# Tokens on the partitions in a two-layer attention and gMLP trunk: q and y transposed by DMA, outputs a step later

## The chip, the cores and the metric

The kernel runs on the 8 cores of one Trainium2 chip. Each core computes a quarter of one of the two sequences, with a halo of 256 tokens on each side, and no core talks to another. The metric is the time in microseconds (us) of the slowest core. Of the three runs of the kernel before, the lowest was 649.05, the highest 651.03 and the median 650.15.

## The reference

```python
for l in range(2):                                    # D_MODEL 1024, SEQ 8192, BATCH 2
    shift, scale, gate = split(silu(c) @ w_ada[l] + b_ada[l])
    h = rms(x) * norm_gain[l] * (1 + scale) + shift
    q, k, v, g_attn, u, v_gm, g_gm = split(h @ w_in[l])   # 512,128,128,512,512,512,512
    q, k = rms(q) * q_gain[l], rms(k) * k_gain[l]     # per head of 64; 8 q heads, 2 kv heads
    # 128-token blocks: each query block sees three key blocks, |distance| <= 128
    p = softmax([q k^T / 8 - slope * dist, sink])[..., :-1]
    attn = p @ v
    sv = einsum('gts,bcsge->bctge', w_s[l], rms(v_gm)) + b_s[l]   # 8 groups, 128-token chunks
    y = concat(attn * silu(g_attn), u * sv * silu(g_gm))          # 1024
    x = x + gate * (y @ w_out[l])
```

## The kernel before

**Work.** A core owns 16 blocks of 128 tokens and computes 20 in layer 0 and 18 in layer 1, so that the halo is there. Two neighbouring blocks form a unit (20 units) and 17 of these are pairs with attention, gMLP and output: pairs 0 to 8 in layer 0, 9 to 16 in layer 1. Units 0, 10 and 19 give only keys and values.

**Stages of a unit.** The DMA brings a block of x into `xres` (f32). ScalarE squares it (`square`) and makes the reciprocal root (`scale`), VectorE multiplies (`normed`, into `xr`), then the block is transposed: on TensorE (`turn`) for units 0 to 3, 11 and 12, by a DMA transpose from the SP queue for the others. VectorE applies adaLN (`modulate`), which gives `hT`: features on the partitions, 256 tokens.

**Projections.** `project` (L416) computes ga, gg, u and q with the weights stationary and the 256 tokens moving: the output has features on the partitions. A call does two groups of 128 features, 16 matmuls of 256 columns, and there are two calls of each section for a pair. `vgm` (L427) has the tokens stationary: 8 matmuls of 512 columns a block. `k_proj` and `v_proj` (L385, L402) run 1 to 3 units ahead. The norm of k and q is a matmul with a block-diagonal matrix of ones (L448 for q), a Ln and an Exp on ScalarE over 512 columns (L829, L832) and a multiplication on VectorE (`q_place`, L1146).

**Attention.** `score` (L463): for block i, key head kv and key block r, 2 matmuls of 256 columns with keys stationary (`Kz` holds keys in one half and distance constants in the other half of the partitions, which adds the slope term). `prob` (L840): Exp into `PT`, keys on the partitions, 4 heads x 128 queries in 512 columns. `weigh` (L479): 3 matmuls of 512 columns with v stationary; `Vaug` also has 64 columns of ones, so the denominator comes out on 64 partitions. `denominator` (L1159) adds the sink, ScalarE inverts by Ln and Exp (L847, L849), GpSimd multiplies by the gate (L1489), `attend` (L1171) multiplies into `yTa`.

**gMLP and output.** `gmlp`: a matmul for the bias (L436) and 8 of 128 columns with `vn` as 64-wide weights (L440). `mixed` multiplies by `ug` into `yTm`. `out` (L496): 8 matmuls of 512 columns for a block and a half of the features, y stationary. VectorE multiplies by the gate and adds to `xres` (L1183, L1186), SP stores it to `x1` or `out`, and loads the next x into the same slot.

**Order.** Every engine runs a list written out by hand. A `step(g)` does pair g, the q of pair g+1, keys and values of a unit ahead, and the outputs of block 1 of pair g−1. Pairs 0 and 1 are in `opening`, step 8 (layer change) in `eighth`, pair 16 in `last`. PSUM has 8 banks: 3 and 4 for scores, 5 and 6 for attention output, 0, 7, 1 and 2 (bA, bB, bC, bD) for all else; a group waits until its bank has been read. SP issues in order: stores, loads of x and DMA transposes (L1608). GpSimd issues in order: the weight loads, which cast f32 to bf16, and copies of keys.

## Time and profile before

| what | value |
|---|---|
| runs, lowest, median, highest | 649.05, 650.15, 651.03 us |
| span of the profiled execution, slowest core (core 2) | 652.0 us; the page has no other time of this execution |
| spans of the 8 cores | 644.0 to 652.0 us |
| TensorE busy | 593.8 us, 91% |
| VectorE, ScalarE, GpSimd busy | 430.8, 401.4, 130.3 us |
| DMA moved | 76.05 MB, 117 GB/s mean |
| x<-sb_xres, sb_xres<-x, each 512 KB | landed 4.4 and 4.0 us after issue (median) |

Busy time of TensorE has the pipeline's tail in it: a matmul of 512 columns shows as 379 ns, and they follow each other more closely than that. A step is the work of one pair, and the chain of waits shows where each begins.

### The profile page before, as it was taken

The page shows a single profiled execution, that of the slowest core. Times are in us where ns is not written, and L with a number is a line of the kernel's source. Part 1 is how long each engine was busy: PE and PEld are TensorE (multiplying, and loading weights), DVE is VectorE, ACT ScalarE, POOL GpSimd, SP SyncE. Part 2 cuts the span into 40 slices and gives each one's busy share as a digit, 9 for nine tenths or more (in the row PEclk, how much of TensorE's full clock was granted, in tenths as well). Part 3 has the DMA queues.
Part 4 walks back from the last instruction along what each step waited for, and adds up shares of the span by engine and source line. Part 5 has one row for each costly group of instructions (what it writes and reads, how often), then busy time and mean ns, then how long its engine had stood idle before and what let it go on. Part 6 is the DMA issues. An engine that isn't in the chain of part 4 may idle for free.

```text
span 652.0 us, 14165 instructions; the slowest of 8 cores (644.0 to 652.0 us)
## 1 busy us (share of the span) xinstructions
PE 593.8 (91%) x4760; PEld 418.5 (64%) x4829; DVE 430.8 (66%) x769; ACT 401.4 (62%) x762; POOL 130.3 (20%) x162
## 2 busy tenths in 40 slices
PE   0158899999999999999999989999999999999996
PEld 0047676576767677676767666767676767767662
DVE  0274465857767585858597856768585959494866
ACT  2123867557757475857676665757575858575661
POOL 6023100402231211111112313020202020212110
PEclk9997999999999999999999999999999999999999
DMA  8999998784699364323346958432314131301002
GB/s 147 207 201 164 202 197 158 141 196 80 145 185 182 82 116 114 106 76 87 82 115 120 209 111 142 150 113 42 113 48 109 50 92 72 95 35 52 20 16 97
DMA packets 45442, 76.05 MB, mean 117 GB/s; under 512 B 30516, under 2 KB 30644, under 8 KB 43452
## 3 DMA queue, kind: packets, MB, share of 16 engines
q0 software_dynamic: 6624, 31.98, 29.7%
q1 hardware_dynamic: 38748, 43.16, 22.9%
q8 instruction: 40, 0.66, 0.4%
q14 instruction: 30, 0.25, 0.1%
HBM read 79.07 MB, written 17.83 MB: 149 GB/s over the span
## 4 chain that ended last, share of the span: by engine, by line
PE 77%; DMA 10%; DVE 4%; issue 3%; ACT 2%; SPq 1%; POOL 0%; another core or an unknown queue 0%; DVEq 0%; ACTq 0%; POOLq 0%
PE ps L416 32%; PE ps L496 16%; PE ps L427 8%; PE ps L463 6%; PE ps L479 6%; DMA sb_xres<-xin 4%; DMA x<-sb_xres 2%; DMA sb_xres<-x 2%; PE ps L385 2%; PE ps L402 2%; DMA sb_WB<-ada 2%; PE ps L440 1%; PE ps L448 1%; PE ps L436 1%; DVE sb_hT L1081 1%
## 5 line engine op out<-in xcount | busy, mean ns | idle before, releaser
L416 PE MATMUL ps<-sb_hT,sb_WA 128*128 128x256 bf16 x1920 | 224.3, 274 | 3.3 <-ACT sb_sg L782 2.0
L416 PEld LDWEIGHTS ps<-sb_hT,sb_WA 128*128 128x128 bf16 x1920 | 187.8, 98 | 30.0 <-issue 4.5
L840 ACT ACTIVATE sb_PT<-ps 128x512 bf16<-128x512 f32 x204 | 115.0, 588 | 19.9 <-PE ps L463 19.6
L1477 POOL COPY sb_Kz<-sb_Kn 64x1536 bf16<-64x1536 bf16 (+1 forms) x40 | 56.5, 1412 | 218.6 <-DVE sb_Kn L1095 216.0
L1489 POOL TENSOR_TENSOR sb_rden<-sb_rden,sb_sg 128x512 f32<-128x512 f32 x34 | 39.2, 1154 | 209.8 <-ACT sb_rden L849 209.4
L463 PE MATMUL ps<-sb_Qz,sb_Kz 128*128 128x256 bf16 x408 | 70.1, 274 | 2.6 <-ACT sb_PT L840 2.4
L496 PE MATMUL ps<-sb_Wout,sb_yTm 128*128 128x512 bf16 x271 | 69.7, 379 | 0.0
L496 PE MATMUL ps<-sb_Wout,sb_yTa 128*128 128x512 bf16 x251 | 66.1, 382 | 2.8 <-DVE sb_yTa L1171 1.5
L427 PE MATMUL ps<-sb_WA,sb_hT 128*128 128x512 bf16 x260 | 63.5, 379 | 0.7
L1183 DVE TENSOR_TENSOR ps<-ps,sb_gate_bc 128x512 f32<-128x512 f32 x68 | 47.1, 693 | 20.5 <-PE ps L496 20.3
L1146 DVE SCALAR_TENSOR_TENSOR sb_Qz<-ps,sb_cols,sb_tq 64x512 bf16<-64x512 f32 x68 | 51.0, 749 | 8.5 <-ACT sb_tq L832 7.6
L1171 DVE TENSOR_TENSOR sb_yTa<-ps,sb_rden 64x512 bf16<-64x512 f32 x68 | 46.7, 687 | 14.2 <-POOL sb_rden L1489 13.4
L1113 DVE TENSOR_TENSOR sb_ug<-ps,sb_sgg 128x512 bf16<-128x512 f32 x34 | 23.4, 691 | 49.4 <-PE ps L416 49.3
L761 ACT ACTIVATE sb_xr<-sb_xres 128x1024 bf16<-128x1024 f32 x35 | 36.6, 1048 | 28.6 <-DMA sb_xres<-xin 23.7
L1120 DVE TENSOR_REDUCE sb_ssv<-sb_vsq 128x8 f32<-128x512 bf16 x34 | 23.3, 685 | 45.7 <-ACT sb_vsq L809 45.2
L479 PE MATMUL ps<-sb_PT,sb_Vaug 128*128 128x512 bf16 x177 | 50.9, 379 | 2.7 <-DVE sb_yTa L1171 1.0
L1186 DVE TENSOR_TENSOR sb_xres<-ps,sb_xres 128x512 f32<-128x512 f32 x68 | 47.1, 692 | 7.1
L463 PEld LDWEIGHTS ps<-sb_Qz,sb_Kz 128*128 128x128 bf16 x408 | 37.9, 98 | 20.7 <-issue 4.9
L1159 DVE TENSOR_TENSOR sb_rden<-ps,sb_es_sl 64x512 f32<-64x512 f32 x68 | 46.8, 689 | 6.5 <-PE ps L479 4.8
L496 PEld LDWEIGHTS ps<-sb_Wout,sb_yTm 128*128 128x128 bf16 x272 | 26.7, 98 | 32.5 <-issue 0.7
L427 PEld LDWEIGHTS ps<-sb_WA,sb_hT 128*128 128x128 bf16 x272 | 26.4, 98 | 27.7
L496 PEld LDWEIGHTS ps<-sb_Wout,sb_yTa 128*128 128x128 bf16 x272 | 26.4, 98 | 24.3 <-issue 3.6
(115 smaller groups left out, 729.1 us busy)
## 6 DMA issues: line engine op xcount, KB each, us to landing
x<-sb_xres SPq DMA_DIRECT2D x18, 512.0 KB, 4.4
sb_xres<-x SPq DMA_DIRECT2D x17, 512.0 KB, 4.0
out<-sb_xres SPq DMA_DIRECT2D x16, 512.0 KB, 2.6
sb_WB<-ada POOLq DMA_DIRECT2D x12, 512.0 KB, 11.7
sb_xres<-xin SPq DMA_DIRECT2D x12, 512.0 KB, 6.2
sb_Wout<-w_out POOLq DMA_DIRECT2D x4, 1024.0 KB, 38.2
sb_xres<-xin POOLq DMA_DIRECT2D x6, 512.0 KB, 59.2
sb_Wout<-ada POOLq DMA_DIRECT2D x4, 512.0 KB, 24.9
```

The costliest lines, as they stand in the source:

```text
L416: m = nc.tensor.matmul(pj[:, jj * 256:(jj + 1) * 256], lhsT=W[:, kc, c0:c0 + 128], rhs=H[:, kc, :], start=(kc == 0), stop=(kc == 7))
L427: m = nc.tensor.matmul(o[:], lhsT=H[:, kc, i * 128:(i + 1) * 128], rhs=W[:, kc, :], start=(kc == 0), stop=(kc == 7))
L463: m = nc.tensor.matmul(sc4[:, :, h * 64:(h + 1) * 64], lhsT=Kz[kv][:, 2 * r + h, kplace(n, j)], rhs=Qz[p.g % 2][kv][:, :, i * 128 + h * 64 ...
L479: m = nc.tensor.matmul(o[:], lhsT=Vaug[:, kslot(n, j), kv, :], rhs=PT[kv * 3 + r][:], start=(r == 0), stop=(r == 2))
L496: m = nc.tensor.matmul(o[:], lhsT=y, rhs=Wout[:, hf, c, :], start=(c == 0), stop=(c == 7))
L840: nc.scalar.activation(out=PT[kv * 3 + r][:], in_=ps[3 + t % 2][:], func=AF.Exp).then_inc(s_pt, 1)
L1146: x = nc.vector.scalar_tensor_tensor(out=Qz[p.g % 2][kv][half, 2 * jp:2 * jp + 2, :].rearrange("p a b -> p (a b)"), in0=ps[bk][half], scal ...
L1159: nc.vector.tensor_tensor(out=rden[o, :].rearrange("p (a b) -> p a b", a=4), in0=ps[5 + kv][d, :].rearrange("p (a b) -> p a b", a=4), in1= ...
L1171: x = nc.vector.tensor_tensor(out=yTa[i][h], in0=ps[5 + kv][h, :].rearrange("p (a b) -> p a b", a=4), in1=rden[h, :].rearrange("p (a b) -> ...
L1183: nc.vector.tensor_tensor(out=ps[bk][:], in0=ps[bk][:], in1=gate_bc[:, p.l, cols], op=ALU.mult).then_inc(s_om, 1)
L1186: nc.vector.tensor_tensor(out=xs, in0=ps[bk][:], in1=xs, op=ALU.add).then_inc(s_oa, 1)
L1477: nc.gpsimd.tensor_copy(out=Kz[kv][half, :, c:c + n.w], in_=bass.AP(tensor=v.tensor, offset=v.offset, ap=[list(v.ap[0]), [0, 6], list(v.ap ...
```

## The change

The tokens come to stand on the partitions in q, ga, gg and u too. What it does:

- `project` has the tokens stationary and 512 feature columns moving, 8 matmuls a block, and is used for ga, gg, u, vg and q.
- q: ScalarE squares, VectorE sums each head (`q_reduce`), ScalarE takes Ln and Exp of 8 columns, `q_norm` multiplies into `qx`, which already holds the slope constants, and a transpose makes `Qz` (8 heads x 256 queries). The gains of q and k are multiplied into one. The transpose is a DMA issued by SP, but on TensorE with a VectorE copy for pairs 0 and 1.
- `weigh` has the probabilities stationary and 65 columns of v moving (64 and a one): 12 matmuls for a block and key head. The denominator is one column for each head.
- The denominator is inverted by VectorE (`invert`), which also multiplies gate and reciprocal (`weight`), in place of ScalarE and GpSimd.
- `attend` and `mixed` write `y`, tokens on the partitions, and two DMA transposes a block (`y_turn`, one for each half) make `yT`. On TensorE: pair 0, and block 1 of the last pair.
- All four outputs of a pair are in the next step. `refill` follows one step later.
- gMLP: the bias by a table `hot`; 8 matmuls of 64 columns with `WsT` stationary.
- Units 11 and 12 are also transposed by DMA, `eighth` is gone, and unit 10 is normed as a whole. Unit 1 is modulated by ScalarE.
- The layer-1 sections gg, ga, vg, u go to the places of q, gg, ga, vg, and are loaded in steps 7 to 9; the ada pieces in steps 2, 4, 5 and 6, each behind the ga projection.

```diff
-        def project(p, sec, jp, bk, signal, freed):
+        def project(p, sec, i, bk, signal, freed):
...
+                m = nc.tensor.matmul(o[:], lhsT=H[:, kc, i * 128:(i + 1) * 128], rhs=W[:, kc, :],
+                                     start=(kc == 0), stop=(kc == 7))
...
         def gmlp(p, i, bk):
...
-                m = nc.tensor.matmul(o[h, (gr // 2) * 128:(gr // 2 + 1) * 128], lhsT=vn[i][:, gr * 64:(gr + 1) * 64],
-                                     rhs=WsT[:, p.l, gr, :], start=False, stop=(gr == 7), skip_group_check=True)
+                m = nc.tensor.matmul(o[:, e], lhsT=WsT[:, p.l, gr, :], rhs=vn[i][:, e], start=False, stop=(gr == 7),
...
         def weigh(p, i, kv):
-                m = nc.tensor.matmul(o[:], lhsT=Vaug[:, kslot(n, j), kv, :], rhs=PT[kv * 3 + r][:], start=(r == 0),
-                                     stop=(r == 2))
+            for a in range(4):
+                for r in range(3):
+                    n, j = keys(p, i, r)
+                    m = nc.tensor.matmul(o[:, a * 65:(a + 1) * 65], lhsT=PT[kv * 3 + r][:, a * 128:(a + 1) * 128],
+                                         rhs=Vaug[:, kslot(n, j), kv, 0:65], start=(r == 0), stop=(r == 2))
```

The new step on TensorE, VectorE and SP (what a step does on ScalarE follows from these):

```python
# TensorE
score(a, 0, 0, 0); gg(a, 0, bA); weigh(prev, 1, 1); score(a, 0, 0, 1); ga(a, 0, bB); gg(a, 1, bC)
score(a, 0, 0, 2); ga(a, 1, bD); out(prev, 0, 0, bA); score(a, 0, 1, 0); out(prev, 0, 1, bB)
score(a, 0, 1, 1); vg(a, 0, bC); score(a, 0, 1, 2); up(a, 0, bD); weigh(a, 0, 0)
out(prev, 1, 0, bA); k_proj(kvs[0], bB); weigh(a, 0, 1); score(a, 1, 0, 0); k_norm(kvs[0], bB)
qp(b, 0, bC); gmlp(a, 0, bD); score(a, 1, 0, 1); out(prev, 1, 1, bA); v_proj(kvs[0], bB)
vg(a, 1, bC); score(a, 1, 0, 2); score(a, 1, 1, 0); up(a, 1, bD); score(a, 1, 1, 1)
ada1(g, 0, bA); qp(b, 1, bB); weigh(a, 1, 0); score(a, 1, 1, 2); gmlp(a, 1, bC); ada1(g, 1, bA)
# VectorE
q_norm(a, 1, bB); mixed(prev, 1, bC); denominator(prev, 1, 1); invert(prev, 1)
turned_by_dma(turn_at(g - 1)[0]); weight(prev, 1); attend(prev, 1)
out(prev, 0, 0, bA); out(prev, 0, 1, bB); normed(units[norms[-1]]); v_reduce(a, 0); v_norm(a, 0, bC)
gated_u(a, 0, bD); denominator(a, 0, 0); out(prev, 1, 0, bA); denominator(a, 0, 1); invert(a, 0)
k_place(kvs[0], bB); q_reduce(b, 0); mixed(a, 0, bD); q_norm(b, 0, bC); weight(a, 0); attend(a, 0)
out(prev, 1, 1, bA); v_place(kvs[0], bB); v_reduce(a, 1); v_norm(a, 1, bC); gated_u(a, 1, bD)
ada1(g, 0, bA); denominator(a, 1, 0); q_reduce(b, 1); ada1(g, 1, bA)
# SP
refill(pairs[g - 2]); y_turn(prev, 1, 1); q_turn(a, 1); y_turn(prev, 1, 0); store(prev, 0)
y_turn(a, 0, 0); y_turn(a, 0, 1); q_turn(b, 0); store(prev, 1); turn(n)
```

## Rows read from the trace of the kernel before

**Rows 1.** The page: busy time by engine; shares of the chain.

```profile
PE 593.8 (91%) x4760; PEld 418.5 (64%) x4829; DVE 430.8 (66%) x769; ACT 401.4 (62%) x762; POOL 130.3 (20%) x162
PE 77%; DMA 10%; DVE 4%; issue 3%; ACT 2%; SPq 1%; POOL 0%; another core or an unknown queue 0%; DVEq 0%; ACTq 0%; POOLq 0%
```

**Rows 2.** The chain, in order of time: start, us, what.

```profile
415.13 5.24 PE ps L416 x48
...
481.50 5.24 PE ps L416 x48
...
496.19 1.73 PE ps L496 x8
...
514.69 5.24 PE ps L416 x48
```

**Rows 3.** Timeline of TensorE at step 9 and step 11: start, us, instructions.

```profile
376.95 5.40 PE L416 MATMUL ps<-sb_hT,sb_WA 128*128 128x256 bf16 x48
...
480.24 0.38 PE L436 MATMUL ps<-sb_Rb,sb_mats 128*128 128x512 bf16 x1
480.55 0.41 PE L440 MATMUL ps<-sb_WsT,sb_vn 128*64 128x128 bf16 x8
480.89 0.61 PE L463 MATMUL ps<-sb_Qz,sb_Kz 128*128 128x256 bf16 x4
...
500.37 1.06 PE L402 MATMUL ps<-sb_WB,sb_hT 128*128 128x128 bf16 x16
501.26 1.91 PE L416 MATMUL ps<-sb_hT,sb_WA 128*128 128x256 bf16 x16
...
503.66 0.39 PE L448 MATMUL ps<-sb_qsq,sb_mats 128*128 128x512 bf16 x1
503.89 0.60 PE L463 MATMUL ps<-sb_Qz,sb_Kz 128*128 128x256 bf16 x4
...
510.40 0.81 PE L479 MATMUL ps<-sb_PT,sb_Vaug 128*128 128x512 bf16 x3
511.05 1.03 PE L496 MATMUL ps<-sb_Wout,sb_yTa 128*128 128x512 bf16 x4
```

**Rows 4.** Timeline of TensorE in the opening: matmuls of one column.

```profile
33.55 1.42 PE L328 MATMUL ps<-sb_cond_bf,sb_WB 128*128 128x1 bf16 x48
34.83 1.84 PE L328 MATMUL ps<-sb_cond_bf,sb_Wout 128*128 128x1 bf16 x64
```

**Rows 5.** Groups of instructions by shape: busy us, mean ns of one, idle before.

```profile
L1127 DVE TENSOR_TENSOR sb_vn<-ps,sb_ssv 128x512 bf16<-128x512 f32 x34 | 23.3, 685 | 4.4 <-ACT sb_ssv L817 4.2
L1095 DVE SCALAR_TENSOR_TENSOR sb_Kn<-ps,sb_kg,sb_tk 128x256 bf16<-128x256 f32 x17 | 8.2, 483 | 2.1 <-ACT sb_tk L803 1.6
L1194 DVE TENSOR_TENSOR sb_adacol<-ps,sb_cols 128x4 f32<-128x4 f32 x4 | 0.6, 162 | 2.0 <-PE ps L356 2.0
...
L840 ACT ACTIVATE sb_PT<-ps 128x512 bf16<-128x512 f32 x204 | 115.0, 588 | 19.9 <-PE ps L463 19.6
L814 ACT ACTIVATE sb_ssv<-sb_ssv,sb_eps_col 128x8 f32<-128x8 f32 x34 | 10.2, 299 | 1.6 <-DVE sb_ssv L1120 0.6
```

**Rows 6.** DMA: transposes (all, then at 174); engines by stretch; software queue.

```profile
L1608 SPq DMA_TRANSPOSE sb_hT<-sb_xr x27: 1232/1275/7447, 113.1 to 587.0; - x27
DMA to landing us min/median/max: 3.0/3.2/13.7
...
L1608 SPq DMA_TRANSPOSE sb_hT<-sb_xr x2: 3775/5611/7447, 174.5 to 178.3; - x2
DMA to landing us min/median/max: 10.8/12.2/13.7
...
588.00:590.00 2.00, 2.00 (x21) 1.80 (x19) 0.00 (x0) 1.63 (x2) 0.00 (x0) 1.00 0.69 131
174.00:190.00 16.00, 15.05 (x141) 10.84 (x141) 8.34 (x15) 7.67 (x16) 2.92 (x2) 1.00 1.02 187
...
q0 software_dynamic: 6624, 31.98, 29.7%
```

The transposes' rows give ns of SP (min/median/max); the two stretches give its length, busy us of PE, PEld, DVE, ACT and POOL with counts, granted clock, DMA share and GB/s; the last row packets, MB and the share of 16 engines over the span.

More of the change, by code:

```diff
@@ L740, in tensor_program @@
         opening()
[L741 to L744 removed]
+        for g in range(2, NPAIR - 1):
             step(g)
@@ L1277, in step @@
-            if g == 6:
-                normed(10)
+            kvs, norms = kv_at(g), norm_at(g)
+            late = g in (2, 7)
+            q_norm(a, 1, bB)
+            mixed(prev, 1, bC)
+            denominator(prev, 1, 1)
+            invert(prev, 1)
+            if g != 8:
+                turned_by_dma(turn_at(g - 1)[0])
+            weight(prev, 1)
+            attend(prev, 1)
+            if g == 8:
+                turned_by_dma(units[10])
+                turned_by_dma(units[11])
+            if g == 7:
+                normed(units[10])
@@ new lines, in step @@
+            out(prev, 0, 0, bA)
+            out(prev, 0, 1, bB)
+            if norms and not late:
+                normed(units[norms[-1]])
+            v_reduce(a, 0)
+            v_norm(a, 0, bC)
+            gated_u(a, 0, bD)
+            denominator(a, 0, 0)
+            out(prev, 1, 0, bA)
+            denominator(a, 0, 1)
+            invert(a, 0)
+            k_place(kvs[0], bB)
+            q_reduce(b, 0)
+            mixed(a, 0, bD)
+            q_norm(b, 0, bC)
+            weight(a, 0)
@@ L1280, in opening @@
+            attend(a, 0)
+            out(prev, 1, 1, bA)
+            v_place(kvs[0], bB)
+            v_reduce(a, 1)
+            if g == 8:
+                v_place(kvs[1], bB)
+            v_norm(a, 1, bC)
+            gated_u(a, 1, bD)
+            if late:
+                normed(units[norms[-1]])
+            if g == 8:
+                k_place(kvs[1], bA)
+            ada1(g, 0, bA)
+            denominator(a, 1, 0)
+            q_reduce(b, 1)
+            ada1(g, 1, bA)
         def opening():
@@ L1332, in opening @@
[L1332 to L1344 removed]
+            v_norm(p0, 1, bC)
+            q_reduce(p2, 0)
+            q_norm(p2, 0, bB)
+            y_copy(p0, 1, 0, bC)
@@ L1577, in gpsimd_program @@
             step(g)
-        weight(pairs[-1], 1)
     def sync_program():
```

1445 lines of the change are left out of this document (686 added, 759 removed).

## Prediction

> **What bounds the kernel now.** I read the busy times first, then the chain that ended last, then one steady step instruction by instruction, and last the DMA side. TensorE is busy 91% of 652.0 us, VectorE 66%, ScalarE 62%, GpSimd 20%, and the chain is 77% TensorE [rows 1]. The chain shows the period: the three chained projections that open a step begin at 415.13, 481.50 and 514.69, so a steady step takes 33.2 us (the first two are two steps apart) [rows 2]. Inside it nothing is idle: in the timeline each TensorE group starts where the one before it stops streaming [rows 3]. (A group's duration there has the pipeline's tail in it. The price of a group is the distance to the next start.) So in layer 1 a step costs what TensorE streams, and an edit to any other engine is worth something only if it opens or closes a wait of TensorE. Steps 8 and 9, where layer-1 weights arrive, are the exception: step 9 runs from 376.95 to 415.13, 38.2 us, 5.0 more than a steady one [rows 2, 3].
>
> **TensorE, per pair.** Prices from start to start [rows 3]: a weighing by 3 matmuls of 512 columns 511.05−510.40 = 0.65 us; the q-norm matmul 503.89−503.66 = 0.23; the gMLP unit 480.89−480.24 = 0.65, of which its 8 matmuls are 0.34; 16 matmuls of 128 columns 501.26−500.37 = 0.89, that is 55.6 ns each; 16 matmuls of 256 columns 5.24/3 = 1.75 against 8 of 512 columns 1.73 [rows 2].
> The change:
> - ga, gg, u, q become 8 groups of 8x512 instead of 16x256: −8 x 0.02 = −0.15.
> - the q-norm matmul goes: −2 x 0.23 = −0.45.
> - weighing becomes 12 matmuls of 65 columns with the probabilities as weights. The trace has no such shape. Below it stand matmuls of one column with 128x128 weights: 48 in 34.83−33.55 = 1.28, or 26.7 ns each [rows 4]. Above it stands 55.6 ns at 128 columns. What separates those two is about the streaming of 127 columns, with the weight load hidden; at 65 columns streaming needs half of 53, so it lies near the lower row. I take 29.5 ns: 0.35 instead of 0.65, −4 x 0.30 = −1.2. Bounds 26.7 ns (−1.3) and 55.6 ns (+0.07).
> - gMLP gets full 128-wide weights and 64 columns: 8 x 29.5 = 0.24 plus one 512-column matmul 0.22 = 0.46 instead of 0.65: −0.4 for two. At 55.6 ns it would be 0.66, so 0.
> Scores, k, v, vg and the output projection keep their columns. The sum is −2.2, a step of about 31.0, and 17 pairs give −36.6 us.
> The trace's 55.6 ns also meets a rule that speaks against this edit. The Trainium skill, "TensorE: Matmul & The Clock Gate", section "Back-to-back issue gap", says that a real stream of weight loads and matmuls sustains about 81 ns per matmul at N=128, not the isolated gap. By that rule 48 weighing matmuls would be an estimated 3.9 us a pair and the change would lose over 1 us a step there; this kernel's row at N=128 disagrees with it.
> - Moves: units 11 and 12 no longer turn on TensorE (32 transposes), while pairs 0 and 1 turn q (32) and pair 0 and the last y half-blocks (24) there. Net +24, at 55.6 ns +1.3.
>
> **The other engines.** VectorE drops q_place (4 instructions), the 64x512 denominators and attends (8); it gains 2 q_reduce and 2 q_norm (as v_norm, 0.685), 2 gate-times-reciprocal products (I take the same 0.685; ends 0.4 and 0.7, the neighbouring 256- and 512-element rows), 4 attends at 256 elements (0.48) and 6 small ones (0.16) [rows 5]. That is about 23 us of a step, as now. ScalarE loses the 512-wide Ln and Exp of the denominator and of q for 8-wide ones (0.30). Both have room; they matter through banks. The tight place: q's second half ends on TensorE about 3.5 us before the ga projection wants the same bank. Between stand Square (0.59), q_reduce (0.69), the next step's first probability ahead of the scale on ScalarE (0.59), Ln and Exp (0.5) and q_norm (0.69); the first probability is released by a score about 1.4 after q ends, so q_norm ends near 3.4 to 3.5 [rows 5]. Behind a late q_norm on VectorE wait mixed, the modulates and the weight product; TensorE waits for the bank at once. I charge 0.2 us a step, 3 us in all; without cover it is 1 us a step.
>
> **DMA.** One transpose holds the 16 DMA engines 0.69 x 2 = 1.4 us (588 to 590), costs SP 1.28 us and lands 3.2 us after its issue [rows 6]. A step now has 2; after the change it has 6 in size (x 2, q 2, y 4 halves), so SP spends some 8 us and the DMA engines 8.4 us of 31. Idle, that is hidden: q of the next pair's first block is issued behind two y halves about 4 us ahead of its first score (attend about 25, three issues to 28.5, landed about 30.4, wanted at 31). y has until 8 us into the next step, which is what a step later buys. Under load it is not: the pair at 174 cost SP 3.8 and 7.4 us and landed after 10.8 and 13.7, with the DMA share at 1.0 [rows 6]. The software queue moved 31.98 MB in 29.7% of 652, 0.165 MB/us [rows 6]; the loads beyond the opening (6 MB of ada, 7.5 MB of layer-1 weights) are 82 us of all engines. The ada pieces are issued behind the ga projection, 8 us into a step, 2 MB of them is 12 us, so they are mostly through when y and q are turned. Steps 8 and 9 are not so lucky: gg, ga, vg (3 MB, 18 us) with 14 us of stores, loads and transposes fill step 8, and u and Wout the next; u is also issued behind the copies of unit 11's keys on GpSimd and wanted 14 us into step 9. I charge 8 us for one late q turn or y turn in step 8 or 9, 3 at step 10 (Wout in front of the turns), 1 for ada: 12 in all against the 5.0 lost now, so +7. Bounds: −5 (nothing waits) and +60 (below).
>
> **Opening and end.** In the opening the second unit's modulates go to ScalarE beside VectorE, but q takes a longer road (reduce, scale, norm, turn, copy) with PE order behind it; nothing excludes either sign, ±8, taken as 0. At the end the last block goes through weight, attend, turn and copy before its projections: +1.5 (bounds 0 and 4).
>
> **Sum.** 652.0 − 36.6 + 1.3 + 3 + 7 + 1.5 = 628.2. The profiled span is 652.0, the median of the runs 650.15, 1.85 lower; on that scale 626.
>
> **Rivals.**
> - Small matmuls do not pack (B). If the 60-odd short ones a pair cost 55.6 ns, the step saves only 0.15 + 0.45 − 4 x 0.07 = 0.3 in place of 2.2: 626 + 17 x 1.9 = 658 at full price; with weights hidden but half the gap left (42 ns) 641. For it: the 64-wide gMLP matmuls have a distance of 43 ns today, though they stream 128 columns [rows 3]. Against it: 26.7 ns at one column. I put it at 645.
> - Transposes under load (C), the side that is slower than before. Place: the SP queue in steps 2 to 5 and 7 to 9. If every transpose costs what the pair at 174 did (5.6 us of SP, 8 issues a step, 45 us against a step of 31), a loaded step grows by 14 us; with four of them 56, time about 674. It decides against the change once the waits exceed 626 to 650, 24 us more than charged. For it: in-order waits on SP, where a late y half holds back the q turn, and the share of 1.0. Against: loads are only 82 us long and placed in the gaps.
> - The Trainium skill, "DMA: Bandwidth & Descriptors", section "Queues, rings and completion order", says each DMA engine takes turns between queues a whole packet at a time; that would make exactly the many small packets of a transpose wait behind weight packets, as the 13.7 us landing suggests.
> - The bank chain binds (D): each step 1 us late at ga or the second vg: +14 over the charge, 640. For it: 0.1 us of slack by my working. Against: nothing in front of it is busy.
> - The opening's q road costs 15 us (E), 641. The change then does what it says and loses it before step 2.
>
> **How the numbers follow.** Forecast 626 with its own range 612 to 638: 0.50. B 0.14, C 0.14, D 0.16, E 0.06. B splits: half faster, a third within 0.3% of 650.15 (648.2 to 652.1), the rest slower. A measurement of this kernel spreads by 0.3% (649.05 to 651.03), so less than that is no change. Faster: 0.50 + 0.07 + 0.16 + 0.06 + 0.02 of C = 0.81; same 0.05; slower 0.14. The range 608 to 656 leaves out half of C and a thin lower end where steps 8 and 9 lose nothing and the opening gains.
>
> **What would show it.** Steady steps of the chain at 31.0 to 31.3 us and a weighing at 0.35 us: TensorE right. 32.5 with no idle: B. Idle on ga or vg released by q_norm: D. Idle on the first score of a step, or on the first output projection, released by a DMA with the SP queue behind: C. SP transposes over 3 us and landings over 10 only in steps 8 and 9: my charge. It is wrong altogether if a steady step is not shorter than 32.5.

## The result, and the profile after

The changed kernel took 695.9 us (median of 4 runs, 687.9 to 713.2) against 650.25 us for the kernel before on the same chip. The ratio is 1.063, 95% interval 1.058 to 1.068. The forecast was 626 us, faster. (Times, here and below, are medians of all executions, while ratios and intervals leave out those over 1.5% above the fastest of their kernel or with one die slower at a lower clock, so two kernels are compared by their ratios.)

The page of the changed kernel: busy time by engine, shares of the chain, and the two large DMA queues (packets, MB, share of 16 engines over the span).

```profile
PE 580.7 (85%) x4343; PEld 320.9 (47%) x4343; DVE 392.0 (57%) x833; ACT 344.1 (50%) x698; POOL 90.6 (13%) x128
PE 56%; DMA 18%; DVE 8%; issue 6%; SPq 5%; ACT 5%; POOL 1%; DVEq 0%; ACTq 0%; POOLq 0%
q1 hardware_dynamic: 108656, 60.49, 38.2%
q0 software_dynamic: 6624, 31.98, 27.2%
```

Every engine has less to do than in [rows 1], and the kernel is slower: TensorE's share of the chain fell from 77% to 56%, and DMA and SP's queue rose from 11% to 23%. The software queue is as in [rows 6]. The work went away; waits took its place.

Spans by core, after. Before they were 644.0 to 652.0 us, at clocks of 0.990 to 1.000.

```profile
core 4: 686.8 us, clock 0.963
core 7: 666.5 us, clock 0.977
```

These are the slowest and the fastest. The spread grew from 8 to 20 us, and the time is that of the slowest.

Timeline of TensorE, core 4, in the opening and at the end of a steady step (start, us, instructions, idle before and its releaser):

```profile
50.17 0.27 PE L428 MATMUL ps<-sb_ksq,sb_mats 128*128 128x256 bf16 x1 [0.62 <-ACT sb_ksq L802]
57.73 0.26 PE L406 MATMUL ps<-sb_mats,sb_xr 128*128 128x128 bf16 x1 [7.29 <-DVE sb_xr L1014]
...
607.96 0.53 PE L537 MATMUL ps<-sb_Vaug,sb_PT 128*128 128x65 bf16 x12
608.32 0.38 PE L518 MATMUL ps<-sb_Qz,sb_Kz 128*128 128x256 bf16 x2
608.54 0.38 PE L475 MATMUL ps<-sb_hot,sb_BsT 128*128 128x512 bf16 x1
608.75 0.40 PE L479 MATMUL ps<-sb_vn,sb_WsT 128*128 128x64 bf16 x8
609.84 0.38 PE L518 MATMUL ps<-sb_Qz,sb_Kz 128*128 128x256 bf16 x2 [0.69 <-DMA sb_Qz<-sb_qx]
```

The small matmuls did what was forecast: a weighing takes 608.32 − 607.96 = 0.36 us where [rows 3] had 0.65. The last line is the first fault: the first score of the step waits for the q turn.

The chain, core 4 (start, us, what): two y halves, then two q turns.

```profile
321.95 20.42 DMA sb_yT<-sb_y
...
364.89 20.94 DMA sb_yT<-sb_y
...
437.71 6.69 DMA sb_Qz<-sb_qx
...
638.98 3.05 DMA sb_Qz<-sb_qx
```

That is the second fault, and the largest: a y half lands 20.4 and 20.9 us after its issue. All y turns of the core, by their line (ns of SP min/median/max, then landing in us):

```profile
L1604 SPq DMA_TRANSPOSE sb_yT<-sb_y x62: 1189/1202/15732, 138.8 to 667.7; - x62
DMA to landing us min/median/max: 2.4/2.5/20.9
```

Where the time went, by the distance between the first scores of the steps in the timeline, on the core that was slowest:

| us | before, core 2 | after, core 4 | difference |
|---|---|---|---|
| before the first score | 67.5 | 71.8 | +4.3 |
| steps 0, 1 | 64.6 | 68.6 | +4.0 |
| steps 2 to 6 | 173.6 | 174.0 | +0.4 |
| step 7 | 33.2 | 47.0 | +13.8 |
| step 8 | 37.6 | 46.6 | +9.0 |
| steps 9, 10 | 71.2 | 70.8 | −0.4 |
| steps 11 to 15 | 165.9 | 163.3 | −2.6 |
| step 16 | 38.3 | 44.7 | +6.4 |
| span | 652.0 | 686.8 | +34.9 |

Two rows hold for more than this core, or for less. Step 8 took 46.0 to 53.9 us on the eight cores, 37.6 on all of them before. Step 7 took 33.9 to 37.8 us on the other seven cores: the 47.0 are core 4's alone. In the same way step 9 of the kernel before took 38.0 us on core 2 and 33.2 to 33.7 on the others, so the 5.0 us that the prediction found there were one core's.

TensorE's gain of some 1.7 us a step shows in the last steps in part and is eaten everywhere else. Theory: the turns collide with the loads of layer 1 (steps 7 to 10, part of 2 to 6); the q turn is issued too late behind two y halves (all steps); the opening waits on the written order of ScalarE and VectorE, as does the last step. Rivals: the loads are simply too much for the queue; the transposition itself is slow under load; TensorE or a bank is behind it.

### The profile page after: what moved, and what is told of

Same layout as the page of the kernel before. It is cut to its first block, busy times and chain, and to the rows that moved or that the text cites. A ratio compares the mean times of both kernels' runs of the same rounds, so it can differ in the third digit from the quotient of the medians.

```text
span 686.8 us, 13657 instructions; the slowest of 8 cores (666.5 to 686.8 us)
## 1 busy us (share of the span) xinstructions
PE 580.7 (85%) x4343; PEld 320.9 (47%) x4343; DVE 392.0 (57%) x833; ACT 344.1 (50%) x698; POOL 90.6 (13%) x128
## 4 chain that ended last, share of the span: by engine, by line
PE 56%; DMA 18%; DVE 8%; issue 6%; SPq 5%; ACT 5%; POOL 1%; DVEq 0%; ACTq 0%; POOLq 0%
PE ps L449 30%; PE ps L549 12%; DMA sb_yT<-sb_y 8%; DMA sb_WA<-w_kv 6%; DMA sb_Qz<-sb_qx 5%; PE ps L518 4%; SPq L1604 3%; PE ps L420 3%; PE ps L537 3%; DVE sb_wgt L1161 2%; DVE sb_y L1173 1%; DVE sb_ssq L1096 1%; PE ps L437 1%; ACT sb_qsq L832 1%; SPq L1583 1%
## 5 line engine op out<-in xcount | busy, mean ns | idle before, releaser
L449 PE MATMUL ps<-sb_WA,sb_hT 128*128 128x512 bf16 x1232 | 292.4, 383 | 2.6 <-ACT sb_sg L791 1.2
L449 PEld LDWEIGHTS ps<-sb_WA,sb_hT 128*128 128x128 bf16 x1232 | 117.9, 98 | 126.1 <-issue 10.1
L549 PE MATMUL ps<-sb_Wout,sb_yT 128*128 128x512 bf16 x544 | 132.0, 387 | 24.8 <-DMA sb_yT<-sb_y 21.9
L518 PE MATMUL ps<-sb_Qz,sb_Kz 128*128 128x256 bf16 x408 | 75.9, 275 | 21.3 <-DMA sb_Qz<-sb_qx 12.4
L549 PEld LDWEIGHTS ps<-sb_Wout,sb_yT 128*128 128x128 bf16 x544 | 52.3, 99 | 81.4 <-issue 30.4
L1185 DVE TENSOR_TENSOR ps<-ps,sb_gate_bc 128x512 f32<-128x512 f32 x68 | 47.3, 696 | 68.8 <-PE ps L549 68.6
L1109 DVE TENSOR_TENSOR sb_qx<-ps,sb_ssq 128x512 bf16<-128x512 f32 x34 | 23.5, 692 | 36.9 <-ACT sb_ssq L842 36.9
L1014 DVE TENSOR_SCALAR sb_xr<-sb_xres,sb_msb 128x1024 bf16<-128x1024 f32 x35 | 26.0, 783 | 31.3 <-ACT sb_msb L772 31.3
L760 ACT ACTIVATE sb_xr<-sb_xres 128x1024 bf16<-128x1024 f32 x35 | 36.7, 1054 | 10.7 <-DMA sb_xres<-xin 10.7
L537 PEld LDWEIGHTS ps<-sb_Vaug,sb_PT 128*128 128x128 bf16 x816 | 34.9, 99 | 11.9 <-issue 1.1
L1036 DVE TENSOR_SCALAR sb_hT<-sb_hT,sb_Gc,sb_adacol 128x256 bf16<-128x256 bf16 (+1 forms) x136 | 35.4, 339 | 6.0 <-DMA sb_hT<-sb_xr 6.0
L1079 DVE TENSOR_TENSOR sb_vn<-ps,sb_ssv 128x512 bf16<-128x512 f32 x34 | 23.5, 691 | 26.3 <-ACT sb_ssv L824 26.3
L537 PE MATMUL ps<-sb_Vaug,sb_PT 128*128 128x65 bf16 x816 | 37.0, 195 | 0.0
L832 ACT ACTIVATE sb_qsq<-ps 128x512 bf16<-128x512 f32 x34 | 20.3, 597 | 26.2 <-PE ps L449 25.6
## 6 DMA issues: line engine op xcount, KB each, us to landing
sb_xres<-xin POOLq DMA_DIRECT2D x6, 512.0 KB, 53.7
```

Source lines behind the costliest of these rows:

```text
L449: m = nc.tensor.matmul(o[:], lhsT=H[:, kc, i * 128:(i + 1) * 128], rhs=W[:, kc, :], start=(kc == 0), stop=(kc == 7))
L518: m = nc.tensor.matmul(sc4[:, :, h * 64:(h + 1) * 64], lhsT=Kz[kv][:, 2 * r + h, kplace(n, j)], rhs=Qz[p.g % 2][:, kv * 4:(kv + 1) * 4, i ...
L537: m = nc.tensor.matmul(o[:, a * 65:(a + 1) * 65], lhsT=PT[kv * 3 + r][:, a * 128:(a + 1) * 128], rhs=Vaug[:, kslot(n, j), kv, 0:65], start ...
L549: m = nc.tensor.matmul(o[:], lhsT=yT[i][:, c, :], rhs=Wout[:, hf, c, :], start=(c == 4), stop=(c == 3))
L760: nc.scalar.activation(out=xr[i][:], in_=x[:], func=AF.Square, accum_out=ssb[k][:, i:i + 1]).then_inc(s_xsq, 1)
L832: nc.scalar.activation(out=qsq[:], in_=ps[bk][:], func=AF.Square).then_inc(s_qsq, 1)
```

## Experiments

All edits are to the changed kernel.

**e1: q turn ahead of the y halves.**

```diff
+            q_turn(b, 0)
             y_turn(a, 0, 0)
             y_turn(a, 0, 1)
-            q_turn(b, 0)
```

> The only edit: in each step SP issues the DMA transpose of q of the next pair's first block before the two y half-blocks instead of behind them. Theory O (order on SP): in steps 11 to 15 TensorE waits 0.8 to 1.7 us for q at the step's first score, because two y transposes of 1.2 us each stand ahead of it and wait for attend; the wait goes, a steady step becomes 31.3 to 31.6 us, and the kernel gains 8 to 15 us in all, some of it in steps 9 and 10. Theory P (packets): that wait is small change; the two long waits for yT in steps 7 and 8 (8 to 11 us each) stay, and the time falls by no more than 15. Rival V (volume of DMA): the order of issue moves nothing, the time stays within 3 us of the changed kernel.

Measured: 707.7 us, ratio 1.067 (1.060 to 1.075), an interval that overlaps the changed kernel's: no gain, where 8 to 15 us were expected. The timeline of its core 3 at the end of step 11:

```profile
519.20 0.38 PE L475 MATMUL ps<-sb_hot,sb_BsT 128*128 128x512 bf16 x1
519.42 0.40 PE L479 MATMUL ps<-sb_vn,sb_WsT 128*128 128x64 bf16 x8
519.65 0.38 PE L518 MATMUL ps<-sb_Qz,sb_Kz 128*128 128x256 bf16 x2
```

There is no idle time ahead of the first score: steps 11 to 15 are 31.46 us each (32.3 to 33.2 after), so in a quiet step the q wait is gone. But steps 7, 8 and 9 took 53.7, 51.2 and 40.3 us, with 17.6 and 11.2 us of waiting for y halves in the first two. Step 7 was over 43 us on five of the eight cores, on one in the changed kernel's profiled execution. That the new order is the reason is not shown: e6, which keeps the order, had three such cores.

**e2: no loads of layer 1** (layer 1 computes with the weights of layer 0).

```diff
-            nc.gpsimd.dma_start(out=woff[l, k], in_=w_in[k][l]).then_inc(d_w[k], 16)
+            if l == 0:
+                nc.gpsimd.dma_start(out=woff[l, k], in_=w_in[k][l]).then_inc(d_w[k], 16)
```

> The loads of the layer-1 weights (kv, q, gg, ga, vg, u and the two halves of Wout, 7.5 MB) are left out, layer 1 computes with layer 0's weights. Theory P: the 20 us landings of y and q in steps 7 and 8 go (back to 2.4 to 5 us), steps 7 to 10 become 32 to 34 us each instead of 47.0, 46.6, 36.5 and 34.3 on the slowest core: 25 to 32 us less, about 660. Theory O: the landings stay long, since SP's order is unchanged; less than 10 us.

Measured: 661.9 us, ratio 1.017 (1.014 to 1.021), spans of 649.6 to 658.3 us. Steps 7 to 10 of core 7: 34.9, 38.9, 32.3, 32.3. The y halves and the q turn of step 8 landed after at most 5.2 us on all cores. The loads cause most of the loss, and also the spread.

**e3: the loads in packets of 1 KB instead of 8 KB** (8 DMAs for each section and half of Wout).

```diff
-                nc.gpsimd.dma_start(out=woff[l, k], in_=w_in[k][l]).then_inc(d_w[k], 16)
+                for kc in range(8):
+                    nc.gpsimd.dma_start(out=woff[l, k][:, kc, :], in_=w_in[k][l][:, kc, :]).then_inc(d_w[k], 16)
```

> The layer-1 loads move the same bytes, each section and each half of Wout in 8 DMAs of one k-slice, so a partition's row is 512 to 1024 bytes in SBUF instead of one of 8192. Theory P: a transpose of half a block has 32 packets of 256 bytes for each DMA engine, and while weights load each of them waits for one weight packet of 8192 bytes at 0.62 us, 32 x 0.62 = 20 us, which is the landing seen. With packets of 1 KB at about 0.08 to 0.15 us it lands after 3 to 6 us; steps 7 and 8 fall from 47 and 47 to 34 to 37 us, and the kernel gains 15 to 25. Rival V: what matters is that the engines are full for 3 MB, 18 us, so the landings stay near 20 us and the time within 5 us of the changed kernel, or longer if small packets move fewer bytes a second.

Measured: 679.0 us, ratio 1.047 (1.043 to 1.052). By the ratios that is some 10 us less than the changed kernel, between the 15 to 25 of the theory and the 5 of its rival. Step 7 took 34.1 to 34.7 us on all cores. Step 8 took 37.1 to 46.4 us (core 6, the slowest, had the 46.4), 8 to 9 us less in the middle of the eight cores than in the changed kernel, and its last y half landed after 10.7 to 16.9 us in place of 19.2 to 23.9. Step 9 rose, on core 6 to 41.5 us: it now waited 2.5 us for u's weights too (1.6 to 4.1 on the eight cores).

**e4: the y halves by plain copies** (rows of 1 KB, 128 packets instead of 512; y stays untransposed).

```diff
-            nc.sync.dma_start_transpose(out=yT[i][:, 4 * half:4 * half + 4, :], in_=y[i][:, 512 * half:512 * (half + 1)]
+            nc.sync.dma_start(out=yT[i][:, 4 * half:4 * half + 4, :].rearrange("p c t -> p (c t)"),
+                              in_=y[i][:, 512 * half:512 * (half + 1)]
```

> The y half-blocks are moved by plain DMA copies of rows of 1 KB in place of DMA transposes (yT then holds y untransposed, so the output is not the reference's); q and x are transposed as before. Theory P: a half-block is 128 packets of 1 KB, 8 for each engine instead of 32, so under load it lands after 5 to 6 us instead of 20, and the two long waits of steps 7 and 8 shrink to 0 to 2 us: 15 to 22 us less. An issue costs SP 0.35 us instead of 1.2, so q goes out 1.7 us earlier in each step and its wait goes too: 10 us more. In all 25 to 30 less, near 662. Rival V: the volume is the same, the landings under load stay near 20 and only the 10 us of SP time come back.

Measured: 692.4 us, ratio 1.055 (1.053 to 1.057). Step 7 of core 4 had no wait for a y half (34.7 us), though core 2's took 52.4, and step 8 of core 4 took 63.2. The windows of core 4 there (length, busy us of PE, PEld, DVE, ACT, POOL with counts, granted clock, DMA share, GB/s):

```profile
349.00:354.00 5.00, 5.00 (x25) 2.33 (x24) 4.83 (x21) 3.13 (x5) 0.67 (x2) 1.00 1.36 185
354.00:360.00 6.00, 5.95 (x31) 3.03 (x31) 5.01 (x12) 5.73 (x12) 0.41 (x1) 1.00 1.61 31
360.00:366.00 6.00, 2.10 (x21) 0.95 (x18) 2.74 (x6) 1.24 (x4) 0.00 (x0) 0.85 1.83 47
366.00:372.00 6.00, 0.00 (x0) 0.00 (x0) 0.00 (x0) 0.00 (x0) 0.00 (x0) 0.50 0.22 29
```

A q turn was in flight among the loads, and for 18 us the engines moved 29 to 47 GB/s, after 185 in the window before; the q turn landed after 31.0 us and the plain y copy behind it after 34.1. The same fall shows in e1: there on core 1 step 8 took 69.7 us, and between 349 and 355 us the engines moved 33 GB/s. A count of packets does not give it. It was taken up in e13 and e14.

**e5: in steps 7 to 10 the q and y turns on TensorE.**

```diff
-    q_on_pe = [(0, 0), (0, 1), (1, 0), (1, 1)]
+    on_pe = [7, 8, 9, 10]
+    q_on_pe = [(0, 0), (0, 1), (1, 0), (1, 1)] + [q for g in on_pe for q in ((g, 1), (g + 1, 0))]
...
+            if g in on_pe:
+                q_turn(b, 0, bD)
```

> In steps 7 to 10 of the changed kernel, where the layer-1 weights are loaded, the q and y turns go back to TensorE with VectorE copies (8 + 8 + 16 transposes and 6 copies a step); all else as after. Theory (a turn's 256-byte packets alternate with the 8 KB packets of the loads, so a y half lands 20 us after its issue): steps 7 to 10 fall from 47.0, 46.6, 36.5 and 34.3 us to about 34, 37, 34 and 33 and the time from 696 to 662 to 670. Rival (the weights themselves come late, or the queue is simply full): the waits move to the weights or to the unit turns, and the time stays over 685. Rival (VectorE becomes the bound of those steps by the copies): the waits go to VectorE, steps of 38 us and more, about 680.

Measured: 674.8 us, ratio 1.037 (1.033 to 1.042). Steps 7 to 10 of core 2 came to 38.8, 42.0, 35.7 and 35.6: 12 us less in all, no more waits for a DMA in them but 1.7 us for the q turn issued ahead of step 7, and in steps 9 and 10 some 4 us more than the 31.46 of a step without turns. That is the price of turning on TensorE (e7 shows its parts), and part of why the time missed what was expected. The q waits of the other steps (1.9 to 2.0 us in four of them) stayed.

**e6: the opening's order.** ScalarE squares the third unit before it takes the key scales, VectorE norms it before the keys, the gate bias is loaded after kv.

```diff
             k_square(n0, bB)
+            square(n2)
+            scale(n2)
             k_square(n1, bA)
             k_scale(n0, bB)
             k_scale(n1, bA)
-            square(n2)
-            scale(n2)
```

> Opening alone: ScalarE squares the third unit before the key norms of the first two, VectorE scales it before the key placing, and the gate bias is loaded after the kv weights have landed. Theory (7.3 us of TensorE's idle time before the third unit's turn is order on ScalarE and VectorE): the first score comes at 66 to 68 us instead of 71.8, the whole is 4 to 6 us shorter, about 690 (the load steps scatter by some us). Rival (the start is bound by the landing of the weights): the first score stays at 71 us, time as after.

Measured: 693.9 us, ratio 1.068 (1.061 to 1.075): no change of the whole that can be told from the scatter of the load steps. Its opening, timeline of TensorE on core 6:

```profile
49.34 1.00 PE L406 MATMUL ps<-sb_mats,sb_xr 128*128 128x128 bf16 x15 [0.42 <-DVE sb_xr L1014]
53.82 1.77 PE L449 MATMUL ps<-sb_WA,sb_hT 128*128 128x512 bf16 x4 [3.48 <-DMA sb_WA<-w_q]
```

The 7.3 us ahead of the third unit's transposes are 0.4 now; 3.5 come back as a wait for the q weights. The first score is at 65.8 us against 71.8. The opening's loss was order.

**e7: e5, e6 and q first.**

```diff
+    on_pe = [7, 8, 9, 10]
...
+            square(n2)
+            scale(n2)
             k_square(n1, bA)
...
+            q_turn(b, 0)
             y_turn(a, 0, 0)
```

> e5 and e6 together, and in the steps whose turns go by DMA the q turn is issued ahead of the two y halves. Theory: each gain adds: e5's 662 to 670, less 5 for the opening, less 0.9 us in each of 6 steady steps: 652 to 660, steady steps of 31.5 us. Rival: with the turns moved the slowest core's remaining waits are of x loads and unit turns and nothing adds, 662 or more.

Measured: 658.4 us, ratio 1.014 (1.011 to 1.017), cores within 652.5 and 656.2. The gains add, and in the profiled execution the spread is gone with the turns in the loads' way. Waits of TensorE on its core 0 (us in total, times, longest):

```profile
PE ps L504 <- ACT sb_sgg L812: 4.5, 4, 1.2
PE ps L452 <- DVE sb_yT L1142: 2.1, 5, 0.5
PE ps L452 <- DVE sb_Qz L1134: 1.9, 1, 1.9
PE ps L521 <- DVE sb_Qz L1134: 1.0, 3, 0.3
```

These are what turning on TensorE costs beside its 1.8 us of matmuls a step.

**e8: no loads of layer 1, q first, the opening of e6**, all turns by DMA.

```diff
+            if l == 0:
+                nc.gpsimd.dma_start(out=woff[l, k], in_=w_in[k][l]).then_inc(d_w[k], 16)
...
+            q_turn(b, 0)
             y_turn(a, 0, 0)
```

> All turns by DMA as in the change, no layer-1 weights loaded (layer 1 computes with what lies in the buffers, so the loads' traffic is gone), q turn ahead of the y halves, and the opening of e6. It shows the floor of the change without the collision. Theory: e2 gave 661.9; less 0.8 us a step for 10 steps, less 3 in step 5, less 5 in the opening: 643 to 650. Rival (the slower cores are slow for another reason, as contention of the eight cores for memory): 655 or more.

Measured: 642.3 us, ratio 0.989 (0.987 to 0.990), slightly under what was expected. Without the collision the change is faster than the kernel before by 1.1%, all of steps 9 to 15 at 31.46 us. (The kernel before has its loads still; without them it was not run.) It is also 16 us above the forecast of 626, which had 12 us of waiting for DMA in it. Waits of TensorE behind the first score, the longest in total, first e8's core 6, then core 2 of the kernel before:

```profile
PE ps L518 <- ACT sb_PT L850: 10.1, 6, 2.5
PE ps L437 <- DVE sb_Vaug L1058: 2.1, 1, 2.1
...
PE ps L463 <- ACT sb_PT L840: 2.4, 3, 1.0
```

In all they are 22.1 us in e8, none for a DMA, and 8.2 before. The written order of ScalarE and VectorE costs that: 9.0 us in steps 0 and 1, the rest in steps 2, 6, 7, 8 and 16.

**e9: the loads placed where no y or q turn is in flight.** kv and q of layer 1 wait for a y half's landing, gg for the last unit turn's; four turns of steps 8 and 9 go to TensorE; q first and the opening of e6.

```diff
             if g == 7:
                 po.wait_ge(s_ga, 2 * a.g + 2)
+                po.wait_ge(*y_moved(prev, 1, 0))
                 load_sec(1, "kv")
...
                 po.wait_ge(s_q, 18)
+                po.wait_ge(*turned(units[11]))
                 load_sec(1, "gg")
```

> e7's opening and q-first order, but only three y and q turns of step 8 and the first q turn of pair 10 go back to TensorE (y of pair 7's second block, both halves; q of pair 8's second block; q of pair 10's first block). Instead the loads are put where no turn is in flight: kv and q of layer 1 are issued in step 7 after the y half of pair 6's second block has landed, gg in step 8 after the last unit turn has landed. Theory (the collision is one of time, not of volume): steps 7 to 10 come to 37, 38, 34 and 32 us instead of e7's 39.8, 39.8, 35.7 and 35.6, the time to 646 to 651. Rival (any load beside 256-byte packets costs the slowest core a late turn, and waiting for a turn makes the weights late): steps 7 to 9 over 40, time 655 or more.

Measured: 648.6 us (10 runs), ratio 0.9986 (0.996 to 1.001); steps 7 to 10 of core 6 35.9, 39.3, 32.8 and 31.4. Here gg, ga and vg took 24.8 us from the first issue to the last landing, as in the changed kernel's core 6 (24.4). On the eight cores together TensorE waited for a DMA in steps 7 to 10 once, 0.3 us for u's weights. The same volume in the same time costs little once no turn waits among it.

**e10: e9 with four waits of the written order taken out.**

```diff
             mixed(a, 0, bC)
+            v_place(kvs[0], bD)
             weight(a, 0)
             attend(a, 0)
-            v_place(kvs[0], bD)
...
-                v_proj(kvs[1], bB)
+                v_proj(kvs[1], bD)
```

> e9 with four waits of the written order taken out: in the last step the values of the last unit are placed ahead of the weight product (2.0 us), and the last attend runs ahead of the first output (1.7 us); in step 8 the second unit's values get a bank of their own (2.2 us); in steps 2 and 7 the late unit's squares are split around an exp (2.7 us each, about half back). Theory: 7 to 9 us less than e9, 638 to 643. Rival (a wait removed there is met by the next one on ScalarE or VectorE): less than 3 us gained, 645 or more.

Measured: 645.6 us, ratio 0.9939 (0.992 to 0.996). Faster than the kernel before by 0.6%, though only 3 us under e9 where 7 to 9 were expected: step 16 fell from 45.0 on e9's slowest core to 41.3 (43.6 to 45.0 on all cores, 41.3 to 42.1 here), but the split squares bought nothing (their wait moved to the next exp), and the slowest core had 3.7 us of waiting for a y half in step 5, among modulation weights.

**e11: the modulation weights too wait for a y half's landing.**

```diff
                 po.wait_ge(s_ga, 2 * a.g + 2)
+                po.wait_ge(*y_moved(prev, 1, 0))
                 load_ada1(pc)
```

> e10, and the loads of layer 1's modulation weights in steps 2, 4, 5 and 6 too wait until the y half of the previous pair's second block has landed. Theory: the wait of 3.9 us for a y half in step 5, which only some cores show in e10 and which lies in the slowest of them, goes on all cores: spans 634 to 640, time 638 to 643. Rival (the slowest core of an execution is late for some other reason, and step 5 was its sign and not its cause): time 644 to 647 as e10.

Measured: 650.9 us (6 runs, 642.8 to 732.1; those behind the ratio 642.8 to 645.4), ratio 0.9911 (0.989 to 0.993). The wait for a y half in step 5 is gone: that step took 34.0 us on all cores. But the slowest core, 6, now waits 5.4 us for exponentials of ScalarE in step 7. The interval overlaps e10's, so a gain on e10 is not shown, and the rival stands: step 5 may have been the sign of a late core and not the cause.

**e12: the two waits of e9 alone.**

```diff
+                po.wait_ge(*y_moved(prev, 1, 0))
                 load_sec(1, "kv")
...
+                po.wait_ge(*turned(units[11]))
                 load_sec(1, "gg")
```

> The changed kernel with the two waits of e9 on GpSimd and nothing else: kv and q of layer 1 are issued only when the y half of pair 6's second block has landed, gg when the last unit turn has landed; all turns stay with the DMA queue, no order is changed. Theory (what counts is which turns are in flight): step 7 loses its 10.7 us of waiting for a y half (47.0 to about 36 us), step 8 keeps its wait, since gg, ga and vg still lie beside the y halves at its start, or has more of it; the time is 682 to 690. Rival (the volume of the loads decides): step 7's wait only moves to its end or to step 8's start, time as after, 690 or more.

Measured: 703.4 us, ratio 1.079 (1.076 to 1.082), above the 682 to 690 of the theory and on the side of the rival. Step 7 took 33.9 to 38.0 us on the eight cores, without a wait for a y half, and step 8 took 48.9 to 60.9, on core 5 58.7 us. SP's queue of core 5 there:

```profile
351.23 1.18 SPq L1606 DMA_TRANSPOSE sb_yT<-sb_y  x1
352.50 2.11 SPq L1594 DMA_TRANSPOSE sb_Qz<-sb_qx  x1
354.70 26.18 SPq L1606 DMA_TRANSPOSE sb_yT<-sb_y  x1
```

Three turns went out while gg, ga and vg were issued at 352.5, 354.7 and 356.6; they landed after 17.5, 32.4 and 30.7 us, and SP stood 26 us in one issue. There was something new too, in the windows of the same core:

```profile
446.00:596.00 150.00, 149.99 (x900) 76.14 (x901) 85.24 (x179) 77.49 (x155) 14.01 (x16) 0.81 0.43 99
```

For 150 us TensorE was given 0.81 of its clock, and a step took 37.6 us with hardly a wait; four of the eight cores show it, each for some 160 us, and they lie on both dies: 4 and 5 from 454 us on, 2 and 3 already from 65 us on, long before the loads. The other four cores had spans of 672 to 677 us, so some 30 us between the cores of this run come from the longer wait and the lower clock together, and e12's time is no measure of the two waits; its steps 7 and 8 are.

**e13 and e14: is it the transposition, or the packets?** y as in e4. The q turn becomes a plain copy, in e13 in as many packets of 256 bytes as the turn has, in e14 in 128 packets of 2 KB.

```diff
-            nc.sync.dma_start_transpose(out=Qz[p.g % 2][:, :, i * 128:(i + 1) * 128],
-                                        in_=qx[i].rearrange("p c e -> p (c e)")).then_inc(d_q[i], 16)
+            nc.sync.dma_start(out=Qz[p.g % 2][:, :, i * 128:(i + 1) * 128], in_=qx[i][:]).then_inc(d_q[i], 16)
```

> e4 with q too moved by a plain DMA copy in place of a transpose, in 1024 packets of 256 bytes, as many as the turn has (q and y then stay untransposed and the scores are scaled down so that Exp stays finite; the unit turns remain). Theory (packets alternate, so their number decides, 64 to an engine): as e4, a q copy beside gg, ga and vg lands after 20 us or more, step 8 takes 50 us or more, time 680 to 695. Rival (the transposition in the DMA is what collides): the q copy lands within 10 us, steps 7 to 9 near 35, 38 and 33, time 655 to 668.

> The same with q's copy in 128 packets of 2 KB, 8 to an engine, into a block that lies in one piece (untransposed, scores scaled down, as e13). Theory (the number of packets decides): 8 packets behind 8 of 0.62 us land after 5 to 10 us, steps 7 to 9 near 35, 38 and 34, time 655 to 665, clearly below e13. Rival (the transposition collides): same as e13. Rival (the loads fill the queue whatever lies beside them): as e13, 680 or more.

Measured: e13 675.2 us, ratio 1.039 (1.036 to 1.042); e14 666.1 us, ratio 1.023 (1.018 to 1.028). Windows of e13, core 4, with the q copy among the loads:

```profile
361.00:367.00 6.00, 6.00 (x33) 2.99 (x32) 5.28 (x13) 5.75 (x12) 0.00 (x0) 1.00 1.04 166
367.00:373.00 6.00, 1.74 (x18) 0.79 (x16) 2.22 (x5) 0.72 (x3) 0.00 (x0) 0.81 0.98 196
373.00:379.00 6.00, 0.00 (x0) 0.00 (x0) 0.00 (x0) 0.00 (x0) 0.00 (x0) 0.50 1.03 256
```

The queue kept moving 166 to 256 GB/s, and yet the q copy landed after 23.6 us and step 8 took 50.9: packets of 256 bytes are late beside the loads without any transposition. In e14 the slowest core, 1, did no better in step 8 (52.4 us), but others did, and step 7 took 34.0 us at most in place of e13's 43.4. All eight cores of each profiled execution (us, smallest, median, largest; the last column from issue to landing):

| run | step 7 | step 8 | q's first transfer in step 8 |
|---|---|---|---|
| after | 33.9, 34.0, 47.0 | 46.0, 49.6, 53.9 | 20.1 to 25.1 |
| e2, no loads | 33.9, 34.0, 34.9 | 35.7, 37.1, 38.9 | 4.1 to 4.8 |
| e3, loads in 1 KB | 34.1, 34.2, 34.7 | 37.1, 40.8, 46.4 | 8.5 to 15.5 |
| e4, y copied | 34.0, 35.2, 52.4 | 39.0, 50.3, 64.9 | 9.2 to 35.0 |
| e13, q copied too | 33.9, 37.7, 43.4 | 38.1, 49.7, 51.8 | 5.3 to 25.7 |
| e14, q in 2 KB | 33.9, 33.9, 34.0 | 38.8, 45.6, 52.4 | 5.3 to 18.5 |

Why e14 saves step 7 and only a part of step 8 is a matter of all that the queue holds. Three transfers go out around the start of step 8: a y half, q, a y half. In e14 each has 8 packets to an engine, and on core 1 they were issued at 344.9, 345.4 and 346.9 us and landed after 12.4, 18.5 and 24.1, that is 6.6 and 7.1 us apart, for 8 packets of the loads each. Together they have as many packets as gg, ga and vg (24 to an engine), so the last lands about when the loads end, as in e13. On cores 0, 2 and 5 the first two had landed after 5.2 to 5.4 us, before the loads were in their way, and there step 8 took 38.8 to 39.9 us. This is worked out from the landings; no run was made for it.

e4 and e13 have the same packets. By their ratios they differ by some 10 us, of which the cheaper issue (a copy of q costs SP 0.62 to 0.64 us, a turn 1.24 to 1.27) may explain most; in the middle of the eight cores step 8 is the same. What e13 lacks are the cores of e4 whose engines fell to some 40 GB/s. That it takes a transposition to cause this fall is likely and not shown.

## Why the prediction was wrong, point by point

**TensorE: its prices were right.** A weighing was forecast at 0.35 us, near the lower of the rows it was taken between, and takes 0.36; the gMLP unit at 0.46, and it takes 519.65 − 519.20 = 0.45 in e1. The steady step was forecast at 31.0 plus 0.2 for the bank chain; e1, e8 and e9 have 31.46, 0.3 us more, which was not traced and makes some 5 us in 17 pairs. No bank wait of q_norm shows in a steady step, so rivals B and D fall. (B's own sum has a slip: it takes 4 x 0.07 off the saving, but 0.07 was the bound for all four weighings. It would save 0.5 us a step and come to some 654 us, not 658.) A weight product takes 0.85 us (core 4 of the changed kernel), above both ends taken for it from [rows 5] (0.4 and 0.7):

```profile
L1161 DVE TENSOR_TENSOR sb_wgt<-sb_sg,sb_rinv 128x512 f32<-128x512 bf16 x34 | 28.8, 848 | 0.2 <-DVE sb_rinv L1150 0.2
```

In this kernel 65-column matmuls come 30 ns apart.

**The q turn hidden behind the y halves: wrong, 0.85 us a step.** The step put attend at 25 us, the three issues to 28.5 and the landing at 30.4, before the score at 31. In the trace the y halves are issued at 636.33 and the q turn at 638.98, that is 26.5 and 29.1 us into the step; a y half costs SP 1.20 us though it has half the size of the 1.23 us turn of [rows 6], so SP spends near 10 us a step on its turns and not some 8. It lands at 642.0, 0.7 us after TensorE is ready. In a kernel where the slack was worked out as 0.6 us, "hidden" needed a range.

**DMA in the load steps: wrong, the main cause.** The charge was 12 us gross, 7 net. On core 4 steps 7 to 10 waited 19.1 us for y halves and 6.0 for q turns, and came out 22.4 us longer than before. The landing was taken from the worst pair of [rows 6], 13.7 us, and as one late turn. What was mis-sized is how a turn and a load share the engines. In the stretch 376 to 381 of core 4, with two y halves, a q turn and the gg, ga, vg loads in flight (packets, MB, share of the engines):

```profile
DMA packets 282, 1.08 MB, mean 215 GB/s; under 512 B 156, under 2 KB 156, under 8 KB 156
q0 software_dynamic: 141, 1.02, 97.9%
q1 hardware_dynamic: 140, 0.04, 5.2%
```

One packet of the turns to about one of the loads: 125 of 8 KB, each 0.62 us long (the other 16 of the software queue hold 4 bytes), and 140 of 256 bytes, each some 30 ns. The Trainium skill, "DMA: Bandwidth & Descriptors", section "Queues, rings and completion order", says that an engine goes round the queues a whole packet at a time; the trace agrees. So a turn moves at the pace of the loads until it is through or they are. gg, ga and vg are 384 packets of 8 KB, 24 to an engine, and an estimate from 24 x 0.62 gives 15 us. The three turns in flight have 32, 64 and 32 packets to an engine, more than the loads, so all three landed when the loads ended: at 385.8, 386.6 and 387.1 us on core 4, the last load at 385.6. So it was on every core, within 2 us of the last load and 19.2 to 26.1 us after the issue. (The 32 x 0.62 = 20 us that e3's expectation works out comes near by chance: there are no 32 load packets to wait for.) In step 7 the loads are half the bytes, and on seven cores the same y half landed after 7.4 to 11.6 us, and TensorE waited 2.2 us for it at most.

The 20.42 us on core 4 in step 7 are another thing. There the engines slowed down (the first window; the other two are at the end of the waits of steps 7 and 8):

```profile
328.00:334.00 6.00, 3.77 (x29) 1.82 (x27) 4.84 (x9) 1.68 (x5) 0.00 (x0) 1.00 0.52 68
342.50:346.30 3.80, 3.80 (x20) 2.15 (x21) 1.39 (x2) 0.13 (x1) 0.00 (x0) 0.50 0.72 219
386.00:390.70 4.70, 4.70 (x21) 2.45 (x22) 0.96 (x2) 0.00 (x0) 0.00 (x0) 0.50 0.40 139
```

They moved 68 GB/s, as in e4 and e1; why is open. The other two windows show a cost of a long wait that the sum did not have: TensorE, idle for 10.7 and 8.4 us before, is busy all the time at a granted clock of 0.50, that is 1.2 GHz. An estimate from these windows is 2 us lost behind each.

The prediction named the rule of the packets beside rival C and left its consequence undone; worked out with the packets' rows it has every turn in step 8 wait for the end of the loads, on all cores, and C would have had the larger chance.

**Rival C** gave 674 us on the slower side. It was right in kind and named the right queue. Its place was right in half: of steps 2 to 5 and 7 to 9, the first lost little (2.8 us in step 5), and steps 7 and 8 most.

**Opening: taken as 0, measured +4.3 before the first score and +4.0 in steps 0 and 1.** Together that is 8.3 us, and some 11 against a sum in which pairs 0 and 1 gain 4.3 on TensorE and lose 1.3 by transposes, so the bound of ±8 did not hold. The first part is the order on ScalarE (e6 takes 6.0 back). The forecast named the q road as what could cost there; it was the third unit's norm behind the key scales. In steps 0 and 1 TensorE waits 9.0 us on core 4 where it waited 2.6 before, 3.6 of them for exponentials; no run changed that.

**Order between the engines: wrong.** Behind the opening the sum had 0.2 us a step for a late bank, and nothing else for waits on ScalarE and VectorE before the end. e8 has 22.1 us of waits on ScalarE and VectorE behind its first score, 8.2 before. Only e10 went at those of steps 2, 7, 8 and 16. So the loads are the largest term that failed but not the only one: without them, with q first and the opening mended, the forecast is still missed by 16 us.

**The end: forecast +1.5, measured +6.4.** Some 3.5 of it are two more output projections in the last step, which "a step later" brings and the sum left out; the waits of TensorE in the step rose from 1.5 to 4.1 (1.9 for v_place, 1.5 for attend). By its prices the step should also have gained 2.2, and that part is not traced. e10 takes 3.7 back.

**The slowest core.** The sum was made for one core. When a wait depends on who meets whom in a queue, the eight cores differ (666.5 to 686.8), and the time is the worst of them. In their profiled executions e2 and e7 to e9, without the collision, have spreads of 3.7 to 8.7 us, e13 and e14 still 15 to 21.

**What stays open.** Why the engines move 29 to 47 GB/s for 18 us in e4 when a transposition lies among loads (6 of 32 cores in e1, e4, e12 and the changed kernel moved less than 150 GB/s over the landing of gg, ga and vg, none of 16 in e13 and e14, which have no q or y transposition), and 68 GB/s on core 4 in step 7. The granted clock of 0.81 in e12. What e12 would take with its cores at full clock, and so what the two waits alone are worth.

## What to carry to other kernels

Before a small transfer is moved onto a DMA queue that shares its engines with bulk loads, count the packets to an engine of it and of all that is ahead of it in its queue, and those of the loads in flight. The smaller count times the time of one load packet is the main part of its landing (15 us of 19 to 26 in step 8), not what it takes alone. Then either keep the whole queue in few packets, take the transfer off it, or let the loads wait for its landing: in e9, with four turns also back on TensorE, loads placed so took the same time, and TensorE hardly waited for them. A transfer called hidden by under 1 us of worked-out slack is to be charged that much in every step.
